# Six row buffers for u and four for v in place of five and five

## The diff under test

The two row buffers no longer have the same number of slots: `ubuf` has six and `vbuf` four, so they take the same space together as before. A gather of u row n now waits for the dot of row n - 6 (before: n - 5), a gather of v row n for the use of row n - 4 (before: n - 5). The order of the gathers and all else are as they were.

```diff
 G = 4
-SLOTS = G + 1
+U_SLOTS = G + 2
+V_SLOTS = G
...
-        ubuf = sb("ubuf", [P, SLOTS, D])
-        vbuf = sb("vbuf", [P, SLOTS, D])
+        ubuf = sb("ubuf", [P, U_SLOTS, D])
+        vbuf = sb("vbuf", [P, V_SLOTS, D])
...
-                        pe.wait_ge(v_landed[pick % SLOTS], 16 * (pick // SLOTS + 1))
+                        pe.wait_ge(v_landed[pick % V_SLOTS], 16 * (pick // V_SLOTS + 1))
...
             def fetch_u(n):
-                if n >= SLOTS:
-                    pool.wait_ge(u_free, n - SLOTS + 1)
-                fetch(u_rows, ubuf, u_landed, n)
+                if n >= U_SLOTS:
+                    pool.wait_ge(u_free, n - U_SLOTS + 1)
+                fetch(u_rows, ubuf, u_landed, U_SLOTS, n)
 
             def fetch_v(n):
-                held = n - SLOTS
+                held = n - V_SLOTS
                 if held >= 0 and on_vector(held):
                     pool.wait_ge(v_added, vector_rows(held))
                 elif held >= 0:
                     pool.wait_ge(v_free, tensor_rows(held))
-                fetch(v_rows, vbuf, v_landed, n)
+                fetch(v_rows, vbuf, v_landed, V_SLOTS, n)
```

More of the change, by code:

```diff
@@ L548, in hybrid_step @@
         act_done = sem("act_done")
-        u_landed = [sem(f"u_landed{i}") for i in range(SLOTS)]
-        v_landed = [sem(f"v_landed{i}") for i in range(SLOTS)]
+        u_landed = [sem(f"u_landed{i}") for i in range(U_SLOTS)]
+        v_landed = [sem(f"v_landed{i}") for i in range(V_SLOTS)]
         u_free = sem("u_free")
@@ L1045, in group @@
                         n = tensor_rows(pick)
-                        pe.wait_ge(v_landed[pick % SLOTS], 16 * (pick // SLOTS + 1))
+                        pe.wait_ge(v_landed[pick % V_SLOTS], 16 * (pick // V_SLOTS + 1))
                         pe.wait_ge(diag_built, n)
                         for b in range(2):
-                            mm = pe.matmul(ysum[:, b, :], diag[:, (n - 1) % DIAGS, :], vbuf[:, pick % SLOTS, 512 * b:512 * b + 512],
+                            mm = pe.matmul(ysum[:, b, :], diag[:, (n - 1) % DIAGS, :], vbuf[:, pick % V_SLOTS, 512 * b:512 * b + 512],
                                            start=first and r == rows[0], stop=last and r == rows[-1], skip_group_check=True)
@@ L1941, in add_rows @@
                             continue
-                        dve.wait_ge(v_landed[n % SLOTS], 16 * (n // SLOTS + 1))
+                        dve.wait_ge(v_landed[n % V_SLOTS], 16 * (n // V_SLOTS + 1))
                         if vector_rows(n) - 1 == (vector_rows(PICKS * t - 1) if t else 0):
-                            dve.tensor_scalar(acc[:, :], vbuf[:, n % SLOTS, :], coef[:, i % 2, r:r + 1], None, ALU.mult).then_inc(v_added, 1)
+                            dve.tensor_scalar(acc[:, :], vbuf[:, n % V_SLOTS, :], coef[:, i % 2, r:r + 1], None, ALU.mult).then_inc(v_added, 1)
                         else:
                             dve.wait_ge(v_added, vector_rows(n) - 1)
-                            dve.scalar_tensor_tensor(out=acc[:, :], in0=vbuf[:, n % SLOTS, :], scalar=coef[:, i % 2, r:r + 1], in1=acc[:, :],
+                            dve.scalar_tensor_tensor(out=acc[:, :], in0=vbuf[:, n % V_SLOTS, :], scalar=coef[:, i % 2, r:r + 1], in1=acc[:, :],
                                                      op0=ALU.mult, op1=ALU.add).then_inc(v_added, 1)
@@ L1952, in group @@
                         n = PICKS * t + G * i + r
-                        dve.wait_ge(u_landed[n % SLOTS], 16 * (n // SLOTS + 1))
-                        dve.tensor_tensor_reduce(ubuf[:, n % SLOTS, :], ubuf[:, n % SLOTS, :], h2[:, XBUF[t], :], 1.0, 0.0, ALU.mult, ALU.add,
+                        dve.wait_ge(u_landed[n % U_SLOTS], 16 * (n // U_SLOTS + 1))
+                        dve.tensor_tensor_reduce(ubuf[:, n % U_SLOTS, :], ubuf[:, n % U_SLOTS, :], h2[:, XBUF[t], :], 1.0, 0.0, ALU.mult, ALU.add,
                                                  dot[:, r:r + 1]).then_inc(u_free, 1)
@@ L2009, in _, with fetch @@
         def _(pool):
-            def fetch(rows, buf, landed, n):
+            def fetch(rows, buf, landed, slots, n):
                 t, p = n // PICKS, n % PICKS
-                pool.indirect_dma_start(buf[:, n % SLOTS, :], None, rows, bass.IndirectOffsetOnAxis(eidx[:, t % 2, p:p + 1], 0))\
-                    .then_inc(landed[n % SLOTS], 16)
+                pool.indirect_dma_start(buf[:, n % slots, :], None, rows, bass.IndirectOffsetOnAxis(eidx[:, t % 2, p:p + 1], 0))\
+                    .then_inc(landed[n % slots], 16)
             def fetch_u(n):
-                if n >= SLOTS:
-                    pool.wait_ge(u_free, n - SLOTS + 1)
-                fetch(u_rows, ubuf, u_landed, n)
+                if n >= U_SLOTS:
+                    pool.wait_ge(u_free, n - U_SLOTS + 1)
+                fetch(u_rows, ubuf, u_landed, U_SLOTS, n)
             def fetch_v(n):
-                held = n - SLOTS
+                held = n - V_SLOTS
                 if held >= 0 and on_vector(held):
```

## The computation

```python
def peer(h, w_q, subkeys, u_tab, v_tab):
    ...
    top_s, sel = lax.top_k(cand, PEER_TOPK)
    eidx = jnp.take_along_axis(cidx, sel, axis=-1)
    gates = jax.nn.softmax(top_s.astype(jnp.float32), axis=-1)
    nb = T // TOKEN_BLOCK

    def block(args):
        xb, eb, gb = args
        a = jnp.einsum('td,thkd->thk', xb, u_tab[eb])
        coef = gb.astype(xb.dtype) * jax.nn.gelu(a)
        return jnp.einsum('thk,thkd->td', coef, v_tab[eb])
```

## Baseline

| what | value |
|---|---|
| time, median of 3 runs | 2795.93 us (2779.42 to 2807.28) |
| profiled execution: time, span | 2798.22 us, 2796.4 us |
| TensorE, matmul | 1917.6 us (69%) |
| VectorE | 1718.0 us (61%) |
| GpSimd | 1728.3 us (62%) |
| ScalarE | 508.9 us (18%) |
| mean DMA rate over the span | 336 GB/s |
| gather queue (q0), share of 16 DMA engines | 76.9% |
| first gather, last gather issued | 258.6 us, 2778.6 us |

### Profiler output for the unedited kernel

How to read it: one execution, slowest core, us unless ns; L and a number is a source line. 1 busy time by engine, 2 the same in 40 slices (tenths; PEclk the granted TensorE clock), 3 DMA queues, 4 the chain that set the end, 5 groups by cost and what they waited for, 6 DMA issues and landing times.

```text
span 2796.4 us, 20125 instructions
## 1 busy us (share of the span) xinstructions
PE 1917.6 (69%) x5722; PEld 937.8 (34%) x5722; DVE 1718.0 (61%) x3675; ACT 508.9 (18%) x1321; POOL 1728.3 (62%) x1540
## 2 busy tenths in 40 slices
PE   5879667866676555575676597678656776656666
PEld 3556343522222222252332263436222222222222
DVE  1136676596786455647678645665967666566655
ACT  3231221211111001211211213212111111101111
POOL 0002646677677565666667755464777777777775
PEclk9879868899799787787899898788988999988888
DMA  8745869999999999899999889688989999999998
GB/s 281 261 147 192 312 230 370 358 352 356 336 384 348 402 402 387 311 401 348 364 375 347 317 315 345 234 311 286 326 293 401 380 369 362 351 354 410 404 390 334
DMA packets 299877, 939.94 MB, mean 336 GB/s; under 512 B 34132, under 2 KB 48632, under 8 KB 299768
## 3 DMA queue, kind: packets, MB, share of 16 engines
q0 software_dynamic: 221184, 805.40, 76.9%
q1 hardware_dynamic: 76520, 131.25, 13.2%
q10 hardware_dynamic: 2064, 2.00, 0.2%
HBM read 936.55 MB, written 2.00 MB: 336 GB/s over the span
## 4 chain that ended last, share of the span: by engine, by line
POOL 20%; PE 10%; DMA 8%; issue 7%; DVE 7%; ACT 1%; DVEq 0%; ACTq 0%; SPq 0%
POOL vbuf L2012 10%; POOL ubuf L2012 10%; DMA vbuf<-in_peer_v_dram,eidx 6%; PE ysum L1051 4%; DVE ubuf L1954 2%; PE bank L1017 2%; DMA ubuf<-in_peer_u_dram,eidx 1%; PE bank L767 1%; DVE acc L1947 1%; DMA wring<-in_w_in_dram 1%; PE bank L774 1%; PE bank L1002 1%; DVE scratch L1821 0%; ACT hT L1174 0%; DVE scratch L1836 0%
## 5 line engine op out<-in xcount | busy, mean ns | idle before, releaser
L1051 PE MATMUL ysum<-vbuf,diag 128*128 128x512 f32 x2256 | 1229.5, 683 | 550.8 <-DMA vbuf<-in_peer_v_dram,eidx 455.1
L1954 DVE CUSTOM_DVE_ANT_0 ubuf<-ubuf,h 128x1024 f32<-128x1024 f32 x768 | 924.2, 1226 | 612.8 <-DMA ubuf<-in_peer_u_dram,eidx 595.5
L2012 POOL DMA_INDIRECT ubuf<-in_peer_u_dram,eidx x768 | 847.6, 1104 | 656.4 <-DVE gates L1893 258.1
L2012 POOL DMA_INDIRECT vbuf<-in_peer_v_dram,eidx x768 | 880.5, 1146 | 394.6 <-issue 196.4
L1051 PEld LDWEIGHTS ysum<-vbuf,diag 128*128 128x128 f32 x2256 | 449.8, 215 | 1285.4 <-DMA vbuf<-in_peer_v_dram,eidx 844.4
L1424 ACT ACTIVATE act_dot<-dot 128x4 f32<-128x4 f32 x192 | 39.4, 205 | 1444.0 <-DVE dot L1954 1443.1
L1947 DVE SCALAR_TENSOR_TENSOR acc<-vbuf,coef,acc 128x1024 f32<-128x1024 f32 x198 | 254.1, 1283 | 65.9 <-DMA vbuf<-in_peer_v_dram,eidx 56.5
L1435 ACT ACTIVATE diag<-ident,coef 128x128 f32<-128x128 f32 x564 | 191.9, 393 | 275.7 <-DVE coef L1959 229.2
L767 PE MATMUL bank<-wring,hT 128*128 128x256 f32 (+2 forms) x320 | 115.7, 520 | 13.4 <-ACTq L1180 13.2
L774 PE MATMUL bank<-hT,wring 128*128 128x256 f32 (+1 forms) x640 | 112.5, 338 | 13.8 <-DMA wring<-in_w_in_dram 13.8
L774 PEld LDWEIGHTS bank<-hT,wring 128*128 128x128 f32 x640 | 101.4, 199 | 27.6 <-DMA wring<-in_w_in_dram 16.4
(11 more groups left out here) (189 smaller groups left out, 1253.0 us busy)
## 6 DMA issues: line engine op xcount, KB each, us to landing
wring<-in_w_mod_dram SPq DMA_DIRECT2D x24, 2048.0 KB, 18.6
wring<-in_w_in_dram SPq DMA_DIRECT2D x12, 2048.0 KB, 13.2
wring<-in_w_out_dram SPq DMA_DIRECT2D x8, 2048.0 KB, 17.0
wring<-in_peer_w_q_dram SPq DMA_DIRECT2D x8, 2048.0 KB, 18.1
ubuf<-in_peer_u_dram,eidx POOLq DMA_INDIRECT x768, 6.5
vbuf<-in_peer_v_dram,eidx POOLq DMA_INDIRECT x768, 6.5
wring<-in_w_in_dram SPq DMA_DIRECT2D x8, 1024.0 KB, 8.4
wring<-in_w_in_dram SPq DMA_DIRECT2D x4, 1664.0 KB, 12.4
```

The lines of the kernel that those rows point to most:

```text
L1051: mm = pe.matmul(ysum[:, b, :], diag[:, (n - 1) % DIAGS, :], vbuf[:, pick % SLOTS, 512 * b:512 * b + 512], start=first and r == rows[0], s ...
L1954: dve.tensor_tensor_reduce(ubuf[:, n % SLOTS, :], ubuf[:, n % SLOTS, :], h2[:, XBUF[t], :], 1.0, 0.0, ALU.mult, ALU.add, dot[:, r:r + 1]). ...
L2012: pool.indirect_dma_start(buf[:, n % SLOTS, :], None, rows, bass.IndirectOffsetOnAxis(eidx[:, t % 2, p:p + 1], 0))\
```

## Measured

The edit cost 0.85% of the run time.

| | before | six u, four v |
|---|---|---|
| time, median of 16 runs | 2800.85 us (2779.42 to 2817.87) | 2826.05 us (2814.83 to 2834.41) |
| ratio, 95% interval | | 1.0085 (1.0064 to 1.0107) |
| profiled execution: time, span | 2798.22 us, 2796.4 us | 2803.82 us, 2801.6 us |

The change makes the kernel 0.85% slower, about 24 us. The profiled execution of the changed kernel is quicker than its median, so its span shows only 5 of them. From the first gather to the last it took 2529.2 us against 2520.0. One more execution of the changed kernel, at 2799.85 us, is on record outside the 16; with it and the profiled one the median is 2824.2 us. A second profile of the changed kernel, at 2818.10 us, stands among the experiments.

A forecast was written before the change was run, and what follows sets the result against it. The prediction took GpSimd to set the pace where the change acts. From 2796 us it added 140 for the lost v slot and took off 90 for the sixth u slot: about 2846 us, range 2770 to 2930.

The forecast's parts named there:

- the light stretch: Gathers with little other work beside them: four v slots still open every gate 1 to 2.4 us early, no change.
- the sign: Whole kernel: slower, 140 us lost at v against 90 us won at u; slower by over 1% given 0.52.
- The way to the other side: Long VectorE work: v gates stay open, 105 us return, new waits near 30 us, ending near 2720 us.
- the class within 1%: Whole kernel: time within 1% of before, given a chance of 0.25.
- the two terms of the sum: GpSimd's gates: lost v slot costs 140 us of at most 310; sixth u slot returns 90 of at most 105.
- the prediction's ceiling for the dots: GpSimd's waits for u rows to be used: sixth u slot returns at most 42 x 2.5 = 105 us.

The follow-up runs named there:

- 6, 4, second series: The change itself (six u, four v slots) run again on the same chip as five u, four v: 2818.55 us (6 runs), ratio 1.0074 to before.
- 5, 4, second series: Five u and four v slots, only the v slot taken from the kernel before, run again beside six and four: 2824.03 us (6 runs), ratio 1.0092.

## Looking back

### Why the prediction was right in its direction and about twice too large

**The main cause.** The kernel became slower because v lost its fifth buffer slot. With four v slots alone, u left at five, it took 2831.65 us in one series and 2824.03 us in another, 30 and 22 us above the medians of before in the same series; the recorded ratios are 1.47% (0.71 to 2.24) and 0.92% (0.64 to 1.19). The change as made was 0.85% (0.64 to 1.07) above. The loss of the v slot can account for all of it. The sixth u slot is worth 32 us when v keeps five slots (2770 against 2802 us, both with space won by keeping one of three pooling matrices). When v has four it gives back nothing that can be told from zero: the means over all runs are 2827.8 us without it and 2824.2 with it, with standard errors of 2.8 and 1.4.

**How the slot costs time, as far as the traces show it.** GpSimd issues gathers of u and v rows in strict turns, and TensorE takes a group's v rows only behind other work that the schedule puts first. In the trace one such wait ends with the same row of v before and after the change and is as long (5.88 and 5.98 us), but it now holds back v row 392 in place of 393. One pair of gathers less has been issued when TensorE comes back to the rows. That is one place; over the span the waits for v rows grew by 178.8 us while those for dots fell by 156.6 us.

**Right: the light stretch.** The prediction said that where little other work stands beside the gathers, four slots are enough, since every gate opens 1 to 2.4 us before GpSimd gets to it, and that GpSimd's own pace sets the time. Eighty picks of the last tile took 211.3 us before and 211.7 us after. The Trainium skill, "Perfetto Trace Analysis", section "What 'DMA-bound' means", lists the issuing engine's sequencer as one of the things that a DMA-bound kernel can be bound on, and says that its slices show the making of descriptors and not the data movement. The trace agrees there: gathers start every 1.24 to 1.33 us without a wait, while their data land a median of 6.5 us after the issue. It does not show that GpSimd's pace alone sets the time there, as the prediction took it: the 16 DMA engines had a busy share of 1.01 in the same stretch, so they may set it as well. What it does show is that no gate does.

**Right: the sign, and which gate wins.** The prediction expected more time lost at v than won at u, and waits for TensorE's rows as the larger part: 163.1 to 314.1 us. The way to the other side, v gates that stay open with about 30 us of new waits while 105 us come back, did not happen; the new waits were 178.8 us. The size was another matter: over 1% slower was held the likeliest outcome (0.52), and 0.85% falls into the class within 1%, which was given 0.25.

**Wrong: the two terms of the sum.** The prediction priced the lost v slot at 140 us and the sixth u slot at 90 us back, and added them to +50. The v slot alone measured 22 to 30 us, the u slot 32 us beside five v slots and about nothing beside four, and the two together +24 us. The step that failed is that each gate's waits were priced by themselves, by number of waits times the length of one row or pair, and then added. The prediction had said itself that the sixth u slot is often out of reach, as each u gather stands behind a v gather, and still gave it most of its ceiling. GpSimd's queue is served in order and waits at whichever gate it reaches first, and here most of the time freed at one gate was spent at the next: with only the v slot taken away, waits for dots fell by 129 us though nothing was done for them, and with only the u slot added, 102.5 of the 143.9 us freed at the dots came back as waits for v rows. For the same reason the prediction's ceiling for the dots (42 waits of one pair each, 105 us) was no ceiling: their waits fell by 156.6 us. That the forecast still came within about 20 us (2846 against 2826.05) is in part luck: read as time, both terms were several times too large, and most of the error cancelled in their difference.

**What the waits say of the size.** The sum of GpSimd's waits at all gates goes roughly with the time; the single gates do not. In the table, v rows are the waits for TensorE's rows and VectorE's adds together. Usual gaps are the idle time, about 0.30 us each, in front of gathers that wait for nothing. All but the last column are of the profiled execution, in us.

| slots u, v | dots | v rows | sum of waits | usual gaps | GpSimd busy | profiled execution | median us |
|---|---|---|---|---|---|---|---|
| 6, 5 (one pooling matrix) | 35.4 | 307.4 | 342.8 | 416.8 | 1732.3 | 2768.25 | 2770.06 |
| 5, 5 | 177.1 | 198.2 | 375.3 | 417.5 | 1728.3 | 2798.22 | 2800.85 |
| 5, 5 (one pooling matrix) | 179.3 | 204.9 | 384.2 | 404.7 | 1745.6 | 2805.42 | 2802.00 |
| 6, 4, v one pick later | 43.8 | 348.6 | 392.4 | 405.4 | 1751.1 | 2827.23 | 2818.59 |
| 6, 4 | 20.5 | 377.0 | 397.5 | 402.3 | 1730.7 | 2803.82 | 2826.05 |
| 6, 4, second series | 19.3 | 382.9 | 402.2 | 405.8 | 1736.1 | 2818.10 | 2818.55 |
| 5, 4, second series | 48.2 | 351.1 | 399.3 | 409.5 | 1731.3 | 2811.28 | 2824.03 |
| 5, 4 | 47.8 | 358.8 | 406.6 | 409.2 | 1737.7 | 2830.83 | 2831.65 |

This is bookkeeping and not a forecast: between the first gather and the last, GpSimd is busy, stands in a usual gap or waits. The waits alone do not close it. Six and four has 22 to 27 us more of them than five and five, but 12 to 15 us of that had been usual gaps, and its two profiled executions were 5.6 and 19.9 us longer. The six and four with v one pick later has fewer waits than plain six and four (392.4 against 397.5 us) and its profiled execution is 23 us longer; its gathers kept GpSimd busy for 20 us more.

**Still open.** With v also fetched one pick later, six and four took 2818.59 us (ratio 1.0051, 1.0013 to 1.0088): the gate then stands where it stood before the change and most of the loss stays, so its place in the order alone is not the whole of it. The v rows then land later for their users: VectorE waited 293.0 us for them, in place of 58.2. How the loss divides between rows that GpSimd fetches later and rows that arrive later was not settled.

### What to carry to other kernels

Where two streams are issued in turns from one in-order queue, do not price each gate by itself and add: look at the sum of the queue's idle time over all gates, and expect much of what one gate frees to reappear at the next; here 71% did. What a slot is worth depends on the other gate: the sixth u slot was worth 32 us beside five v slots and nothing measurable beside four. Here v, whose rows are held until a second engine has finished other work, was a bad stream to take a slot from; no run took one from u, so that u would have been the better choice is not shown. Count how far the queue gets before it stalls, and not the total of slots: both kernels have ten.

### What the runs showed of the hardware

A gather's issue does not always take 0.94 us. Before the change, after a wait in the third quarter of the span, VectorE worked off landed rows back to back, and the gathers issued beside it took 1.68 and 1.99 us:

```profile
1712.04 1.22 DVE L1954 CUSTOM_DVE_ANT_0 ubuf<-ubuf,h 128x1024 f32<-128x1024 f32 x1
1712.39 1.68 POOL L2012 DMA_INDIRECT ubuf<-in_peer_u_dram,eidx  x1 [6.46 <-DVE dot L1954]
...
1713.18 1.22 DVE L1954 CUSTOM_DVE_ANT_0 ubuf<-ubuf,h 128x1024 f32<-128x1024 f32 x1
...
1714.33 1.22 DVE L1954 CUSTOM_DVE_ANT_0 ubuf<-ubuf,h 128x1024 f32<-128x1024 f32 x1
1714.37 1.99 POOL L2012 DMA_INDIRECT vbuf<-in_peer_v_dram,eidx  x1 [0.30 <-issue]
...
1716.66 0.94 POOL L2012 DMA_INDIRECT ubuf<-in_peer_u_dram,eidx  x1 [0.30 <-issue]
```

Between 2500 and 2530 us, in the light stretch, gathers beside a single dot took 0.93 to 1.04 us. Counted over the whole trace before: of the 276 gathers whose first 0.94 us lay wholly beside dots and adds of VectorE, 179 took over 1.4 us; of the 363 that had no VectorE instruction of over 0.6 us beside them in that time, none did. So a queue that has waited can catch up at a worse pace just when VectorE catches up too. The Trainium skill, "SBUF — State Buffer", section "Who interferes with whom", says that a VectorE instruction with two inputs in SBUF contends with a GpSimd instruction that reads SBUF. The longer issues beside the back-to-back dots would fit that, but such a dot, too, has two inputs in SBUF, and the gathers beside a single one were not longer. Which part of a gather's issue would be held up is not shown, and no run here isolates it.
